# Twice the buffers for the prompt's gathered rows, and two for the gates

## The chip, the cores and the metric

The kernel runs on one core of a Trainium2 chip. The metric is the device time of one launch in microseconds (us). Engines are named as the profile names them: PE (TensorE, matrix products), DVE (VectorE), ACT (ScalarE), POOL (GpSimd) and SP (SyncE, which here only issues transfers). SBUF is the on-chip memory, PSUM the accumulator banks that PE writes, DRAM the memory off the core. Each engine runs its own instructions in order; they meet through semaphores.

## The reference

One encoder layer is applied to a prompt (256 tokens) and to a sample (1024 tokens), both of width 1024, with the same weights. The first half mixes tokens; the second half is a product-key lookup (PEER), cut here to its core:

```python
def peer_chunk(xc):                       # 128 tokens
    q = (xc @ wq).reshape(128, 8, 2, 64)
    sc = einsum('thcd,hcnd->thcn', q, subkeys)          # 2 x 128 scores a head
    s_top, i_top = top_k(sc, 16)
    cand = s_top[:, :, 0, :, None] + s_top[:, :, 1, None, :]
    best, pos = top_k(cand.reshape(128, 8, 256), 16)    # 16 experts a head
    eidx = ...                                          # expert number, 0..16383
    g = softmax(best)
    act = gelu(einsum('td,thkd->thk', xc, u[eidx]))     # 128 rows of u a token
    return einsum('thk,thkd->td', g * act, v[eidx])     # 128 rows of v a token

x = layer_norm(alpha * x + concat(diff_attention(x), fourier_mix(x)) @ w_out)
x = layer_norm(alpha * x + peer(x))
```

## The kernel before

Tokens stand in ten tiles of 128: tiles 0 and 1 are the prompt, 2 to 9 the sample. The lookup is worked in two ways. For five *gather tiles* (the prompt's two, NG_P, and three of the sample's, NG_S) each of the 128 experts of a token is fetched: POOL issues one indirect DMA that brings 128 rows of 4 KB (one for each token of the tile, 512 KB) into a buffer, and DVE multiplies it with the tokens (`u` rows, giving `act`) or adds it weighted (`v` rows). The other five tiles go through all 16384 experts as matrix products on PE, with a dense table of gates that is kept in DRAM (`spread_gates`).

The stages follow each other:

1. The prompt is projected, mixed and normalised. Then PE projects the sample while DVE makes the prompt's expert numbers (`retrieval`).
2. **The prompt's fill.** 512 gathers (2 tiles x 128 experts x `u` and `v`) go through a ring of RING_P = 4 buffers. POOL issues gather n (L525) when DVE has used row n - 4 (`row_used_p`). DVE takes them in order in `fill` (L1319 for `u`, L1330 for `v`) at four places: `fill(FILL_BEFORE)`, 240 rows, ahead of the sample's attention; `fill_unit`, two rows in each of the 32 units of that attention, save for two units that turn `act` into coefficients (unit ACTS_AT_UNIT, when all 256 `u` rows are used); four rows (FILL_HALF) ahead of each of the 16 half tiles of `add_mix`, which adds the output projection to the residual `xn`; and the rest, 148 rows, after the sample's normalisation. At row FILL_BEFORE POOL also makes the table of distances that the sample's attention needs (L496).
3. Retrieval for the other eight tiles, and the spreading of gates to DRAM.
4. **The mixed rounds**, 64 of them (2035 to 3931 us for all but the ends). In a round PE computes the hidden activations of two blocks of 128 experts (e = 0, 1; L1180) and the outputs of the round before (L1197), while DVE works through a written order:

```python
DVE_ORDER = "1 v0 1 v1 * g0 1 l0 1 u0 g1 a u1 1 a l1 1 a 1 a 1 a"
```

Here `1` is one gathered row (L1580, L1591; `*` stands for the rows that are left, 11 to 13 in all), `g` the product of the activations with the gates of the block (L1614), `l` and `u`, `v` the low parts of activations and weights (L1618, L1405), `a` the addition of one tile of outputs from PSUM (L1659). The gates of a block (320 KB) come by SP's `load_gates` (L448) into one buffer, so those of block 1 are asked for when `g0` has used block 0's; SP's other loads of a round, `load_u` (L443) and `load_v` (L451), stand in the same in-order queue.

What sets the order around the change is thus SP's and POOL's program order, the ring's `row_used_p`, and the written orders of DVE. Nothing is scheduled at run time.

Of the kernel before, what the change touches and what calls it, by code (L numbers as in the profile page):

```python
# [39 lines left out]
P = 128  # L40
D = 1024
# [22 lines left out]
RING_P = 4  # L64
FILL_BEFORE, FILL_UNIT, FILL_HALF = 240, 2, 4
ACTS_AT_UNIT = 8
# [27 lines left out]
def build(nc, x, ln_g, ln_b, w_in, lq1, lk1, lq2, lk2, subln_g, w_f, b_f, w_out, ln1_g, ln1_b,  # L94
          wq, skt, pu, ut, pv, ln2_g, ln2_b, dft_sample, dft_prompt, dft_chan, gates, out):
    ctx = ExitStack()
    with ctx:
# [139 lines left out]
        ring_p = [big[:, 0:D], big[:, D:2 * D], qk[:, 0:D], qk[:, D:2 * D]]  # L237
        assert len(ring_p) == RING_P
# [14 lines left out]
        g_in_sb, hid = gate_sb[:, 0:TD], gate_sb[:, TD:2 * TD]  # L253
# [24 lines left out]
        w_qk_in = [sem(f"w_qk_in{m}") for m in range(8)]  # L278
# [5 lines left out]
        wq_in = [sem(f"wq_in{m}") for m in range(8)]  # L284
# [40 lines left out]
        g_in = sem("g_in")  # L325
# [11 lines left out]
        merged_p = sem("merged_p")  # L337
        acts, gacts, coefs = sem("acts"), sem("gacts"), sem("coefs")
# [18 lines left out]
        def _(sp):  # L357
# [18 lines left out]
            for m in range(8):  # L376
                sp.dma_start(w8[:, m], w_in_v[:, :, m * P:(m + 1) * P]).then_inc(w_qk_in[m], 16)
# [13 lines left out]
            for m in range(8):  # L391
                sp.dma_start(wq_p[:, m], wq_v[:, :, m * P:(m + 1) * P]).then_inc(wq_in[m], 16)
# [3 lines left out]
            load_gains(1, ln1_g, ln1_b)  # L396

# [48 lines left out]
            def load_gates(c):  # L446
                sp.wait_ge(gated, c + 1)
                sp.dma_start(g_in_sb, gates[bass.ds(c, 1), :, :].rearrange("a p n -> (a p) n")).then_inc(g_in, 16)  # L448
# [21 lines left out]
            load_gates(2 * NP - 2)  # L470
            load_gates(2 * NP - 1)
# [5 lines left out]
            sp.wait_ge(gated, 2 * NP + 1)  # L477
# [10 lines left out]
        def _(pool):  # L488
# [110 lines left out]
        def _(act_e):  # L599
# [248 lines left out]
            def peer_round(q):  # L848

                def gelu(e):  # L850
                    c = q * 2 + e
                    act_e.wait_ge(h_mm, c + 3)
                    act_e.wait_ge(al_done, c + 2)
                    evac(hid.rearrange("p (h t) -> p h t", h=2),
                         act_psum[e][:, :, 0:HN], ACT.Gelu_apprx_tanh).then_inc(hid_done, 1)

                def gated_hi(e):
                    act_e.wait_ge(gated, q * 2 + e + 2)
# [33 lines left out]
        def _(pe):  # L892
# [157 lines left out]
            def project_queries(k, w):  # L1050
# [28 lines left out]
            for m in range(8):  # L1079
                pe.wait_ge(w_qk_in[m], 16)  # L1080
                project_qk(0, m, 0, S_PROMPT, m)
# [134 lines left out]
        def _(dve):  # L1216
# [95 lines left out]
            def fill(count):  # L1312

                for n in range(filled[0], min(filled[0] + count, 2 * NG_P * NSLOT)):
# [3 lines left out]
                    if v == 0:  # L1318
                        nc.vector.tensor_tensor_reduce(ring_p[k], ring_p[k], y, 1.0, 0.0, ALU.mult, ALU.add,  # L1319
                                                       act_p[:, t, c:c + 1]).then_inc(row_used_p[k], 1)  # L1320
                    else:
# [4 lines left out]
                        if c == 1:  # L1326
                            nc.vector.tensor_scalar(acc, ring_p[k], coef_p[:, t, c:c + 1], None, ALU.mult)\
                                .then_inc(row_used_p[k], 1)
                        else:
                            nc.vector.scalar_tensor_tensor(out=acc, in0=ring_p[k], scalar=coef_p[:, t, c:c + 1],  # L1330
                                                           in1=acc, op0=ALU.mult, op1=ALU.add)\
                                .then_inc(row_used_p[k], 1)
# [75 lines left out]
            def retrieval(t, gathers):  # L1408
# [157 lines left out]
            dve.sem_inc(gated, 1)  # L1566
# [150 lines left out]
```

## Time and profile before

| | us |
|---|---|
| median of 3 runs (lowest, highest) | 4009.83 (4009.61, 4011.13) |
| the profiled execution, its own time | 4012.11 |
| span of that execution, first to last instruction | 4010.3 |
| busy: PE, DVE, POOL, ACT | 3061.0, 3165.8, 1873.1, 1015.0 |
| the chain that ended last: DVE; issue; DMA | 26%; 11%; 10% |
| of it, gates from `spread_gates` | 9% |

Busy shares (PE 76%, DVE 79%) are means over stages with different limits, so the stage has to be chosen first. In the windows a row gives a stretch, then for each engine its busy us and, in brackets, its count of instructions. A timeline row gives start, duration, engine and line, and in square brackets how long the engine stood idle before it and what ended that. A wait row names who waited, for whom, the total, how often and the longest.

### The profile page before, as it was taken

To read this page: it belongs to the slowest core of one execution; us is meant where nothing else is said; L and a number is where in the kernel's file an instruction comes from. 1 tells how busy PE (TensorE), PEld (TensorE's weight loads), DVE (VectorE), ACT (ScalarE), POOL (GpSimd) and SP (SyncE) were. 2 spreads that over 40 slices of the span, in tenths; PEclk is the share of its full clock that TensorE was granted. 3 is DMA by queue.
4 is the path that set the end of the run, shared out by engine and by line. 5 is a ranking of instruction groups with operands and counts; after the bars stand their busy time and mean duration, and the time that the engine had idled before them with its cause. 6 is when DMAs were issued, how large, how long until landed. Compare 5 with 4: busy or idle time off the path is not lost.

```text
span 4010.3 us, 46783 instructions
## 1 busy us (share of the span) xinstructions
PE 3061.0 (76%) x15309; PEld 2408.8 (60%) x15342; DVE 3165.8 (79%) x5559; ACT 1015.0 (25%) x1791; POOL 1873.1 (47%) x1659
## 2 busy tenths in 40 slices
PE   8899960078879001377779999999999999999995
PEld 5544420055448001265568888888888888888884
DVE  4285566699776679867279899988989999988998
ACT  2210100065101000399922222222222222222221
POOL 0005566633446560288744444544444444454450
PEclk9899985599989555699989999999999999999998
DMA  7018878744777750055688888888888888888884
GB/s 257 0 42 282 303 267 267 257 136 154 239 241 266 264 193 0 1 127 126 150 311 292 298 309 296 308 296 304 294 298 299 299 303 294 298 306 302 295 312 144
DMA packets 447389, 945.85 MB, mean 236 GB/s; under 512 B 193424, under 2 KB 220176, under 8 KB 447248
## 3 DMA queue, kind: packets, MB, share of 16 engines
q0 software_dynamic: 184320, 671.17, 48.2%
q1 hardware_dynamic: 262928, 273.12, 21.7%
q8 instruction: 49, 0.80, 0.1%
q14 instruction: 92, 0.75, 0.1%
HBM read 897.00 MB, written 47.19 MB: 235 GB/s over the span
## 4 chain that ended last, share of the span: by engine, by line
DVE 26%; issue 11%; DMA 10%; ACT 3%; PE 1%; DVEq 0%; SPq 0%; POOL 0%; POOLq 0%; ACTq 0%
DMA gate_sb<-spread_gates 9%; DVE wbuf L1580 6%; DVE xln L1659 6%; DVE xln L1591 3%; DVE peer_sb L1591 3%; DVE gate_sb L1614 3%; ACT uh_sb L601 2%; DVE vl_sb L1405 1%; DVE al_sb L1618 1%; DVE peer_sb L1580 1%; DVE gb L1580 1%; PE twin L1197 1%; DMA spread_gates<-big 1%; ACT big L777 1%; ACT big L785 0%
## 5 line engine op out<-in xcount | busy, mean ns | idle before, releaser
L588 POOL DMA_INDIRECT wbuf<-in_pu,idx_sb x288 | 353.6, 1228 | 385.9 <-DVE gate_sb L1580 297.1
L588 POOL DMA_INDIRECT wbuf<-in_pv,idx_sb x288 | 350.9, 1218 | 369.0 <-DVE xln L1591 154.0
L1197 PE MATMUL twin<-vh_sb,ah_sb 128*128 128x512 f32 x1280 | 420.9, 411 | 108.5 <-DVE xln L1659 102.3
L1180 PE MATMUL twin<-xh_sb,uh_sb 128*128 128x320 f32 x2048 | 469.0, 310 | 21.3 <-DVE ul_sb L1405 21.3
L1180 PE MATMUL twin<-xl_sb,uh_sb 128*128 128x320 f32 x2048 | 469.1, 310 | 0.0
L1180 PE MATMUL twin<-xh_sb,ul_sb 128*128 128x320 f32 x2048 | 469.0, 310 | 0.0
L1197 PE MATMUL twin<-vl_sb,ah_sb 128*128 128x512 f32 x1280 | 402.4, 396 | 0.0
L1197 PE MATMUL twin<-vh_sb,al_sb 128*128 128x512 f32 x1280 | 401.7, 396 | 0.0
L1659 DVE TENSOR_TENSOR xln<-xln,twin 128x1024 f32<-128x1024 f32 x320 | 388.8, 1215 | 1.8 <-PE twin L1197 1.4
L575 POOL TENSOR_SCALAR big<-small,big 128x128 f32<-128x128 f32 x320 | 266.7, 843 | 222.4 <-ACT big L601 185.0
L1180 PEld LDWEIGHTS twin<-xh_sb,uh_sb 128*128 128x128 f32 x2048 | 346.9, 189 | 26.6 <-issue 18.9
L1197 PEld LDWEIGHTS twin<-vh_sb,ah_sb 128*128 128x128 f32 x1280 | 229.7, 192 | 209.5 <-DVE xln L1659 169.2
L1580 DVE CUSTOM_DVE_ANT_0 wbuf<-wbuf,peer_sb 128x1024 f32<-128x1024 f32 x288 | 346.6, 1219 | 9.4 <-DMA wbuf<-in_pu,idx_sb 7.1
L1180 PEld LDWEIGHTS twin<-xh_sb,ul_sb 128*128 128x128 f32 x2048 | 344.3, 189 | 0.0
L1180 PEld LDWEIGHTS twin<-xl_sb,uh_sb 128*128 128x128 f32 x2048 | 344.2, 189 | 0.0
L1045 PE MATMUL twin<-gb,qk 64*128 64x128 f32 x256 | 41.2, 344 | 335.0 <-ACT big L601 334.5
L601 ACT ACTIVATE vh_sb<-wbuf 128x1024 fp32r<-128x1024 f32 x128 | 128.7, 1052 | 615.9 <-PE twin L1197 611.9
L1197 PEld LDWEIGHTS twin<-vl_sb,ah_sb 128*128 128x128 f32 x1280 | 244.2, 191 | 54.6
L1197 PEld LDWEIGHTS twin<-vh_sb,al_sb 128*128 128x128 f32 x1280 | 244.1, 191 | 53.9
L525 POOL DMA_INDIRECT big<-in_pv,idx_sb x128 | 161.5, 1262 | 206.0 <-DVE xln L1330 133.6
L525 POOL DMA_INDIRECT big<-in_pu,idx_sb x128 | 160.9, 1257 | 204.2 <-DVE big L1319 126.3
L977 PE MATMUL twin<-qk 64*128 64x512 f32 (+1 forms) x288 | 77.9, 640 | 230.7 <-DVE small L1265 229.3
(223 smaller groups left out, 6196.7 us busy)
## 6 DMA issues: line engine op xcount, KB each, us to landing
wbuf<-in_ut SPq DMA_DIRECT2D x128, 512.0 KB, 6.8
wbuf<-in_pv SPq DMA_DIRECT2D x128, 512.0 KB, 6.0
gate_sb<-spread_gates SPq DMA_DIRECT2D x128, 320.0 KB, 5.6
spread_gates<-wbuf SPq DMA_DIRECT2D x5, 4096.0 KB, 20.8
spread_gates<-big SPq DMA_DIRECT2D x5, 4096.0 KB, 20.8
wbuf<-in_dft_sample SPq DMA_DIRECT2D x4, 2048.0 KB, 15.1
xln<-in_x SPq DMA_DIRECT2D x10, 512.0 KB, 7.4
out_y<-xln SPq DMA_DIRECT2D x10, 512.0 KB, 2.6
```

Source lines behind the costliest of these rows:

```text
L525: pool.indirect_dma_start(ring_p[n % RING_P], None, (pu, pv)[v], bass.IndirectOffsetOnAxis(ap=idx[:, t, c:c + 1], axis=0))\
L575: last = pool.tensor_scalar(hot[:, 0, 4 * (b % 2) + k, :], iota_row, slot_t[:, 0, t:t + 1], slot_t[:, 2, t:t + 1], ALU.is_equal, ALU.mult)
L588: pool.indirect_dma_start(ring[n % RING], None, (pu, pv)[v], bass.IndirectOffsetOnAxis(ap=idx[:, NG_P + g, c:c + 1], axis=0))\
L601: return nc.scalar.activation(dst, src, func, **kw)
L977: last = nc.tensor.matmul(wide[c][:, k:k + w], qkb[b][rows, h, qt * P:(qt + 1) * P], qkb[b][rows, 4 + h, k:k + w], start=True, stop=True)
L1045: last = nc.tensor.matmul(score_bank(t, n)[:, j * NK:(j + 1) * NK], qkb[b][rows, h, a * P:(a + 1) * P], skb[b][rows, h, :], start=True, st ...
L1180: last = nc.tensor.matmul(act_psum[e][:, h, 0:HN], lhs[:, e, k, :], rhs[:, k, h * HN:(h + 1) * HN], start=(k == 0 and rhs is xh and lhs is ...
L1197: last = nc.tensor.matmul(wide[t % 2][:, 512 * h:512 * h + 512], lhs[:, par, e, toks], rhs[:, e, 512 * h:512 * h + 512], start=(e == 0 and ...
L1580: nc.vector.tensor_tensor_reduce(ring[k], ring[k], xcur, 1.0, 0.0, ALU.mult, ALU.add, act[:, c:c + 1]).then_inc(row_used[k], 1)
L1591: nc.vector.scalar_tensor_tensor(out=acc, in0=ring[k], scalar=coef[:, c:c + 1], in1=acc, op0=ALU.mult, op1=ALU.add).then_inc(row_used[k], 1)
L1614: nc.vector.tensor_tensor(hid, hid, g_in_sb, ALU.mult).then_inc(gated, 1)
L1659: nc.vector.tensor_tensor(xn[:, NG + t, :], xn[:, NG + t, :], wide[t % 2][:, :], ALU.add)\
```

## The change

The prompt's ring becomes eight buffers. The four more are, up to row 276 (FILL_TRUNK), the SBUF places of sample tiles 6 to 9 of `xn`, and after that four places in `big` (`ring_late`). Since those tiles are still needed as the residual in `add_mix`, SP stores them to a new DRAM tensor `kept` once PE has transposed them (four stores of 512 KB), and loads them again after the attention; POOL waits for the stores at row 4, and at row 276 for the end of the output transposes (`ot_ev`), whose source lay in the late places. The division of the rows is new: 216 ahead of the attention, 60 in it, 64 in `add_mix`, 172 after; all 256 `u` rows are used at unit 20 instead of 8. A constant (`options`) that lies in the late places is made after the prompt's rows are merged, and DVE waits for it at its first use.

In the mixed rounds the gates of the two blocks get a buffer each. SP asks for both at the start of its iteration, and each block has its own semaphore. Two groups of semaphores are merged into `block_in` to make room (not shown).

```diff
@@ constants @@
-RING_P = 4
-FILL_BEFORE, FILL_UNIT, FILL_HALF = 240, 2, 4
-ACTS_AT_UNIT = 8
+RING_P = 8
+KEPT = 4
+FILL_BEFORE, FILL_UNIT, FILL_HALF = 216, 2, 4
+ACTS_AT_UNIT = 20
+FILL_TRUNK = FILL_BEFORE + FILL_UNIT * (32 - 2)
@@ buffers @@
-        ring_p = [big[:, 0:D], big[:, D:2 * D], qk[:, 0:D], qk[:, D:2 * D]]
-        assert len(ring_p) == RING_P
+        fixed_p = [big[:, 0:D], big[:, D:2 * D], qk[:, 0:D], qk[:, D:2 * D]]
+        ring_trunk = fixed_p + [xn[:, NT - KEPT + k, :] for k in range(KEPT)]
+        ring_late = fixed_p + [big[:, (16 + k) * D:(17 + k) * D] for k in range(KEPT)]
+        def row_p(n):
+            return (ring_trunk if n < FILL_TRUNK else ring_late)[n % RING_P]
-        g_in_sb, hid = gate_sb[:, 0:TD], gate_sb[:, TD:2 * TD]
+        g_in_two = [gate_sb[:, 0:TD], big[:, 8 * TD + 2 * D:9 * TD + 2 * D]]
+        hid = gate_sb[:, TD:2 * TD]
@@ sync @@
             load_gains(1, ln1_g, ln1_b)
+            sp.wait_ge(xt_ev, 2 * NT)
+            for k in range(KEPT):
+                sp.dma_start(kept[k * P:(k + 1) * P, :], xn[:, NT - KEPT + k, :]).then_inc(kept_out, 16)
...
             sp.dma_start(wfull, w_out_v).then_inc(w_out_in, 16)
+            for k in range(RING_P - KEPT, RING_P):
+                sp.wait_ge(row_used_p[k], len(range(k, FILL_TRUNK, RING_P)))
+            sp.wait_ge(kept_out, 16 * KEPT)
+            for k in range(KEPT):
+                sp.dma_start(xn[:, NT - KEPT + k, :], kept[k * P:(k + 1) * P, :]).then_inc(x_in[NT - KEPT + k], 16)
...
             with sp.Fori(0, NP - 1) as q:
-                load_gates(q * 2)
+                for e in range(2):
+                    load_gates(q * 2 + e, e)
                 for e in range(2):
                     sp.wait_ge(ul_done, q * 2 + e + 2)
                     sp.wait_ge(vl_done, q * 2 + e + 1)
                     load_u(q * 2 + (e + 2), e)
-                load_gates(q * 2 + 1)
                 for e in range(2):
                     sp.wait_ge(ul_done, q * 2 + e + 4)
                     load_v(q * 2 + e, e)
@@ gpsimd @@
+                if n == RING_P - KEPT:
+                    pool.wait_ge(kept_out, 16 * KEPT)
+                    pool.sem_inc(slots_free, 1)
+                if n == FILL_TRUNK:
+                    pool.wait_ge(ot_ev, NT)
+                    pool.sem_inc(slots_free, 1)
                 if n >= RING_P:
                     pool.wait_ge(row_used_p[n % RING_P], n // RING_P)
                     pool.sem_inc(slots_free, 1)
-                pool.indirect_dma_start(ring_p[n % RING_P], None, (pu, pv)[v],
+                pool.indirect_dma_start(row_p(n), None, (pu, pv)[v],
...
+            pool.wait_ge(merged_p, NG_P)
             options()
             pool.wait_ge(iota_done, 5)
-            pool.wait_ge(merged_p, NG_P)
@@ vector @@
+                    if t >= NT - KEPT and half == 0:
+                        dve.wait_ge(x_in[t], 32)
                     dve.wait_ge(wo_mm, n + 1)
...
+                        if c == 0:
+                            dve.wait_ge(iota_done, 3 if early else 5)
...
             fill(2 * NG_P * NSLOT)
-            dve.wait_ge(iota_done, 5)
...
-            dve.sem_inc(gated, 1)
+            dve.sem_inc(gated, 2)
...
             def gated_part(q, e):
                 dve.wait_ge(hid_done, q * 2 + e + 3)
-                dve.wait_ge(g_in, q * 32 + 16 * (e + 1))
-                nc.vector.tensor_tensor(hid, hid, g_in_sb, ALU.mult).then_inc(gated, 1)
+                dve.wait_ge(g_in[e], q * 16 + 16)
+                nc.vector.tensor_tensor(hid, hid, g_in_two[e], ALU.mult).then_inc(gated, 1)
```

On POOL, around the table of distances (IOTA) ahead of the sample's attention, the gathers of the prompt's `u` rows stood so before (a row with x2 is two gathers; `big`, `qk` and `xln` are the SBUF blocks in which the buffers lie, `xln` the one with `xn`):

```order
L525 DMA big<-in_pu,idx_sb 128x1024 x2
L525 DMA qk<-in_pu,idx_sb 128x1024 x2
L496 IOTA wbuf 128x1920
L525 DMA big<-in_pu,idx_sb 128x1024 x2
L525 DMA qk<-in_pu,idx_sb 128x1024 x2
```

and stand so now:

```order
L551 DMA big<-in_pu,idx_sb 128x1024 x2
L551 DMA qk<-in_pu,idx_sb 128x1024 x2
L551 DMA xln<-in_pu,idx_sb 128x1024 x4
L516 IOTA wbuf 128x1920
L551 DMA big<-in_pu,idx_sb 128x1024 x2
L551 DMA qk<-in_pu,idx_sb 128x1024 x2
L551 DMA xln<-in_pu,idx_sb 128x1024 x4
```

Eight gathers instead of four go round before a buffer comes again, and four of the eight write into the sample's rows.

On POOL, at the end of the sample's attention, the `v` rows before go on in the pairs of `big` and `qk` of the first fence; around row 276 there stands now:

```order
L551 DMA big<-in_pv,idx_sb 128x1024 x2
L551 DMA qk<-in_pv,idx_sb 128x1024 x2
L551 DMA xln<-in_pv,idx_sb 128x1024 x4
L551 DMA big<-in_pv,idx_sb 128x1024 x2
L551 DMA qk<-in_pv,idx_sb 128x1024 x2
L551 DMA big<-in_pv,idx_sb 128x1024 x6
```

The row `big` x6 is where the ring changes its four places: it holds the late ones and then the next two fixed ones, and its first gather is row 276, which waits for `ot_ev`.

On SP, the loop over the mixed rounds, one iteration (`ISA` is a wait, `REGISTER_ALU` the counting; `gate_sb` and `big` as targets of `spread_gates` are the gates' buffers), before:

```order
L448 ISA
L448 DMA gate_sb<-spread_gates 128x640
L463 REGISTER_ALU
L443 ISA
L443 DMA wbuf<-in_ut 128x1024
L463 REGISTER_ALU
L443 ISA
L443 DMA wbuf<-in_ut 128x1024
L448 ISA
L448 DMA gate_sb<-spread_gates 128x640
L468 REGISTER_ALU
L451 ISA
```

and now:

```order
L468 ISA
L468 DMA gate_sb<-spread_gates 128x640
L467 REGISTER_ALU
L468 ISA
L468 DMA big<-spread_gates 128x640
L463 ISA
L463 DMA wbuf<-in_ut 128x1024
L484 REGISTER_ALU
L463 ISA
L463 DMA wbuf<-in_ut 128x1024
L488 REGISTER_ALU
L471 ISA
```

The second load of gates moved up past the two loads of `u`, from behind them to the start of the iteration, into a buffer of its own.

## Rows read from the trace of the kernel before

**Rows 1.** Page, 2: busy tenths of PE in 40 slices of 100.3 us.

```profile
PE   8899960078879001377779999999999999999995
```

**Rows 2.** Windows of six stretches; columns as in the first line.

```profile
core 0: us, PE busy (x) PEld busy (x) DVE busy (x) ACT busy (x) POOL busy (x), PEclk, DMA share, GB/s
160.00:200.00 40.00, 35.68 (x203) 32.10 (x204) 7.66 (x10) 12.78 (x28) 0.00 (x0) 1.00 0.00 1
301.00:570.00 269.00, 261.36 (x607) 113.77 (x607) 156.86 (x256) 31.17 (x51) 161.04 (x127) 1.00 0.83 284
600.00:700.00 100.00, 0.00 (x0) 0.00 (x0) 63.13 (x103) 0.00 (x0) 67.00 (x52) 0.50 0.81 267
1200.00:1478.00 278.00, 100.39 (x505) 88.17 (x504) 179.65 (x142) 19.83 (x43) 168.56 (x140) 0.69 0.79 263
2035.00:3931.00 1896.00, 1790.77 (x9750) 1582.81 (x9749) 1722.00 (x1958) 431.99 (x509) 919.75 (x756) 0.99 0.86 301
2730.00:2735.00 5.00, 5.00 (x35) 4.91 (x35) 4.98 (x9) 2.09 (x3) 4.35 (x3) 1.00 1.03 405
```

**Rows 3.** Waits, whole span: who waited for whom, us in total, times, longest.

```profile
PE twin L977 <- DVE small L1265: 229.3, 2, 228.7
```

**Rows 4.** Timeline of DVE: both long fills, first row and end; start, us, what, idle before.

```profile
300.99 1.22 DVE L1319 CUSTOM_DVE_ANT_0 big<-big,xln 128x1024 f32<-128x1024 f32 x1
...
793.79 1.16 DVE L1255 TENSOR_SCALAR wbuf<-wbuf 128x1920 f32<-128x1920 f32 x1
...
1187.73 1.28 DVE L1330 SCALAR_TENSOR_TENSOR xln<-big,xln 128x1024 f32<-128x1024 f32 x1
...
1478.61 1.23 DVE L1336 TENSOR_TENSOR xln<-xln,big 128x1024 f32<-128x1024 f32 x1
```

**Rows 5.** DMA queue from 600 to 700 us (packets, MB, share); then landing of L525 there.

```profile
q0 software_dynamic: 7333, 26.71, 80.5%
...
DMA to landing us min/median/max: 4.9/5.6/6.4
```

**Rows 6.** Timeline of DVE, then of POOL, in that stretch.

```profile
602.71 1.23 DVE L1319 CUSTOM_DVE_ANT_0 qk<-qk,xln 128x1024 f32<-128x1024 f32 x1 [0.91 <-DMA qk<-in_pu,idx_sb]
...
605.28 1.23 DVE L1319 CUSTOM_DVE_ANT_0 big<-big,xln 128x1024 f32<-128x1024 f32 x1 [1.34 <-DMA big<-in_pu,idx_sb]
...
602.91 1.84 POOL L525 DMA_INDIRECT qk<-in_pu,idx_sb  x1 [0.30 <-issue]
605.05 0.93 POOL L525 DMA_INDIRECT qk<-in_pu,idx_sb  x1 [0.30 <-issue]
```

**Rows 7.** Timeline after the sample's attention: PE, then DVE.

```profile
1032.06 110.13 PE L1028 MATMUL twin<-wbuf,big 128*128 128x512 f32 x256 [1.03 <-DMA wbuf<-in_w_out]
...
1030.22 1.29 DVE L1330 SCALAR_TENSOR_TENSOR xln<-big,xln 128x1024 f32<-128x1024 f32 x1
...
1039.23 0.69 DVE L1303 SCALAR_TENSOR_TENSOR xln<-xln,twin 128x512 f32<-128x512 f32 x1 [4.13 <-PE twin L1028]
...
1164.49 0.68 DVE L1303 SCALAR_TENSOR_TENSOR xln<-xln,twin 128x512 f32<-128x512 f32 x1
```

**Rows 8.** Timeline of one mixed round: SP, then DVE.

```profile
2702.10 0.33 SPq L448 DMA_DIRECT2D gate_sb<-spread_gates  x1
2706.27 6.47 SPq L451 DMA_DIRECT2D wbuf<-in_pv  x2
2713.27 0.33 SPq L448 DMA_DIRECT2D gate_sb<-spread_gates  x1
...
2708.43 0.83 DVE L1614 TENSOR_TENSOR gate_sb<-gate_sb 128x640 f32<-128x640 f32 x1 [2.33 <-DMA gate_sb<-spread_gates]
```

**Rows 9.** Waits from 2035 to 3931 us.

```profile
DVE gate_sb L1614 <- DMA gate_sb<-spread_gates: 128.0, 57, 3.0
...
PE twin L1197 <- DVE xln L1659: 101.5, 87, 7.8
...
DVE ul_sb L1405 <- ACT uh_sb L601: 38.9, 62, 1.7
```

More of the change, by code:

```diff
@@ L94, in build @@
 def build(nc, x, ln_g, ln_b, w_in, lq1, lk1, lq2, lk2, subln_g, w_f, b_f, w_out, ln1_g, ln1_b,
-          wq, skt, pu, ut, pv, ln2_g, ln2_b, dft_sample, dft_prompt, dft_chan, gates, out):
+          wq, skt, pu, ut, pv, ln2_g, ln2_b, dft_sample, dft_prompt, dft_chan, gates, kept, out):
     ctx = ExitStack()
@@ L277, in build @@
         gain_in = [sem(f"gain_in{k}") for k in range(3)]
-        w_qk_in = [sem(f"w_qk_in{m}") for m in range(8)]
+        block_in = [sem(f"block_in{m}") for m in range(8)]
         w_vf_in = [sem(f"w_vf_in{m}") for m in range(2)]
@@ L283, in build @@
         w_out_in = sem("w_out_in")
-        wq_in = [sem(f"wq_in{m}") for m in range(8)]
         sk_in = sem("sk_in")
@@ L324, in build @@
         v_in = [sem(f"v_in{e}") for e in range(2)]
-        g_in = sem("g_in")
+        g_in = [sem(f"g_in{e}") for e in range(2)]
         uh_done, ul_done = sem("uh_done"), sem("ul_done")
@@ L337, in build @@
         merged_p = sem("merged_p")
+        kept_out = sem("kept_out")
         acts, gacts, coefs = sem("acts"), sem("gacts"), sem("coefs")
@@ L376, in _ @@
             for m in range(8):
-                sp.dma_start(w8[:, m], w_in_v[:, :, m * P:(m + 1) * P]).then_inc(w_qk_in[m], 16)
+                sp.dma_start(w8[:, m], w_in_v[:, :, m * P:(m + 1) * P]).then_inc(block_in[m], 16)
             for t in range(NT_P, NT):
@@ L391, in _ @@
             for m in range(8):
-                sp.dma_start(wq_p[:, m], wq_v[:, :, m * P:(m + 1) * P]).then_inc(wq_in[m], 16)
+                sp.dma_start(wq_p[:, m], wq_v[:, :, m * P:(m + 1) * P]).then_inc(block_in[m], 16)
             sp.wait_ge(ln_in_done, NT)
@@ L444, in load_u, with load_gates @@
                     .then_inc(u_in[e], 16)
-            def load_gates(c):
+            def load_gates(c, e):
                 sp.wait_ge(gated, c + 1)
-                sp.dma_start(g_in_sb, gates[bass.ds(c, 1), :, :].rearrange("a p n -> (a p) n")).then_inc(g_in, 16)
+                sp.dma_start(g_in_two[e], gates[bass.ds(c, 1), :, :].rearrange("a p n -> (a p) n")).then_inc(g_in[e], 16)
             def load_v(c, e):
@@ L469, in _ @@
                     load_v(q * 2 + e, e)
-            load_gates(2 * NP - 2)
-            load_gates(2 * NP - 1)
+            for e in range(2):
+                load_gates(2 * NP - 2 + e, e)
             for e in range(2):
@@ L476, in _ @@
             sp.wait_ge(y_add, ND * NP + ND)
-            sp.wait_ge(gated, 2 * NP + 1)
+            sp.wait_ge(gated, 2 * NP + 2)
             sp.wait_ge(coefs, 2 * NG_S)
@@ L857, in gated_hi @@
                 def gated_hi(e):
-                    act_e.wait_ge(gated, q * 2 + e + 2)
+                    act_e.wait_ge(gated, q * 2 + e + 3)
                     if e == 0:
@@ L1068, in project_queries @@
                     n = 8 * k + m
-                    pe.wait_ge(wq_in[m], 16 * (b + 1))
+                    pe.wait_ge(block_in[m], 16 * (b + 2))
                     if n >= 2:
@@ L1079, in _ @@
             for m in range(8):
-                pe.wait_ge(w_qk_in[m], 16)
+                pe.wait_ge(block_in[m], 16)
                 project_qk(0, m, 0, S_PROMPT, m)
@@ L1318, in fill @@
                     if v == 0:
[L1319 removed]
+                        nc.vector.tensor_tensor_reduce(row_p(n), row_p(n), y, 1.0, 0.0, ALU.mult, ALU.add,
                                                        act_p[:, t, c:c + 1]).then_inc(row_used_p[k], 1)
@@ L1326, in fill @@
                         if c == 1:
-                            nc.vector.tensor_scalar(acc, ring_p[k], coef_p[:, t, c:c + 1], None, ALU.mult)\
+                            nc.vector.tensor_scalar(acc, row_p(n), coef_p[:, t, c:c + 1], None, ALU.mult)\
                                 .then_inc(row_used_p[k], 1)
                         else:
-                            nc.vector.scalar_tensor_tensor(out=acc, in0=ring_p[k], scalar=coef_p[:, t, c:c + 1],
+                            nc.vector.scalar_tensor_tensor(out=acc, in0=row_p(n), scalar=coef_p[:, t, c:c + 1],
                                                            in1=acc, op0=ALU.mult, op1=ALU.add)\
@@ L1406, in weight_lo, with retrieval @@
                     .then_inc(done, 1)
-            def retrieval(t, gathers):
+            def retrieval(t, gathers, early=False):
                 def begin():
@@ L1526, in retrieval @@
                 return out_p + [indices, gates_b]
-            dve.wait_ge(iota_done, 3)
             for t in range(NT_P):
-                for piece in retrieval(t, True):
+                for piece in retrieval(t, True, t < NT_P):
                     piece()
@@ L1534, in _ @@
             attend(1, fill_unit)
+            assert filled[0] == FILL_TRUNK
             add_mix(1, lambda n: fill(FILL_HALF))
             fill(2 * NG_P * NSLOT)
-            dve.wait_ge(iota_done, 5)
             for t in range(NT_P, NG):
-                for piece in retrieval(t, True):
+                for piece in retrieval(t, True, t < NT_P):
                     piece()
@@ L1711 @@
     args.append(nc.dram_tensor("spread_gates", (NK, P, TD), F32, kind="Internal").ap())
+    args.append(nc.dram_tensor("kept_rows", (KEPT * P, D), F32, kind="Internal").ap())
     args.append(nc.dram_tensor("out_y", (T, D), F32, kind="ExternalOutput").ap())
```

4 lines of the change are left out of this document (3 added, 1 removed).

## Prediction

> **What bounds the kernel now.** I read the views in this order: the page's slices for where PE stands idle, the windows of those stretches for which engine is busy instead, the waits for what ended the idleness, and then timelines of the few microseconds in which a row or a round turns over.
>
> The slices show two holes of PE, about 570 to 800 us and 1300 to 1500 us, and from 2000 us on a PE that is nearly full [rows 1]. The first hole ends with one wait of 228.7 us on DVE's first attention step [rows 3]. In the windows of both holes no engine is full: from 600 to 700 us DVE is busy 63 us, POOL 67, the DMA engines 81% [rows 2]. So it is not an engine that bounds the prompt's fill but the round trip of a buffer. A gather lands 5.6 us (median) after its issue [rows 5], the product takes 1.23 us [rows 6], POOL must start again; four buffers share a trip of some 7.7 us, and 52 gathers in 100 us [rows 2] are 1.92 us each.
>
> The mixed rounds, 2035 to 3931 us, are another case: DVE is busy 1722.0 and PE 1790.8 of 1896 us [rows 2]. Of DVE's 174 us without work, 128.0 end with the landing of gates and 38.9 with a copy by ACT; of PE's 105.2, 101.5 end with an addition by DVE [rows 9]. The timeline shows why: SP asks for the second block's gates at 2702.10, just after the first block's product, and the second product waits 2.33 us for them [rows 8].
>
> **The change part by part.** The sum is made against the profiled execution, 4012.1 us (span 4010.3), which is 2.3 above the median.
>
> *Price of a row, R.* With eight buffers the round trip allows 7.7 / 8, about 1 us, and something else decides. DVE needs 1.23, POOL 0.93 + 0.30 [rows 6]. The DMA queue of the gathers was busy 80.5 us for 26.71 MB, 50.9 gathers of 0.524 MB [rows 5]: 1.58 us each if it never stood idle. POOL is the doubtful one. The gather issued at 602.91 took 1.84 us, 0.91 more than the one at 605.05; the first started 0.20 us into DVE's product of 602.71, and the 1.03 us that were left of that product are about what it took longer; the second started with DVE idle, and the product of 605.28, which began inside it, did not delay it [rows 6]. So an issue that falls into a product waits for its end. At one row in 1.6 us POOL can start at the end of each product and be through 1.23 us later, so the two fit, but with little room. I take R = 1.68: the queue's 1.58, the nearest row, and a tenth for three servers of almost one speed that wait for each other. Bounds: 1.58, and 1.92 as now.
>
> The Trainium skill, "SBUF — State Buffer", section "Who interferes with whom", speaks against the change here: a DVE instruction with two SBUF inputs and a GpSimd instruction that reads SBUF exclude each other for the whole instruction. The trace agrees on the issue (1.84 against 0.93) and not on the reverse, since the product takes 1.23 either way. Without the rule R would be 1.58 and the sum 37 us lower; where it bites at every issue is the slow rival below.
>
> *First fill.* Before, 240 rows from 300.99 to 793.79 [rows 4]. After, 216, of which eight have landed during the retrieval: 208 x 1.68 = 349 us. Transfers by SP disturb it up to 570 us: 127 gathers in 269 us [rows 2] are 2.12 each, 0.20 more than the 1.92 of the quiet stretch, together 25 us. With about 7 us for the first product and the last landing the fill ends at 300.99 + 381 = 682. PE's work ahead of the attention ends near 570 [rows 1, 2], so all of it counts: **-112**.
>
> *Attention.* The same two rows a unit, ready in time; twelve units do `u` instead of `v` rows, 1.23 against 1.28 us [rows 4, 6]: **-1**.
>
> *Row 276 and `add_mix`.* DVE now starts on ready rows at 1030.22; the first addition is at 1039.23, the last at 1164.49, while PE's 110.13 us of output projection end at 1142.2 [rows 7]. New is a wait: POOL may issue row 276 only when the output transposes are copied out, just before PE's 1032.06; it lands 5.6 later, and SP's loads of 2.1 MB of kept rows, put behind the output weights, take some 6 us of the DMA engines at 330 GB/s (267 at a share of 0.81 [rows 2]). Behind the waiting row on DVE stand all additions; the first comes at about 1044 instead of 1039, which PE, eight banks ahead, doesn't feel. From there a half tile costs 4 x 1.68 = 6.7 us of rows against PE's 110.13 / 16 = 6.9, so the last addition comes at about 1145: **-20** (bounds: 0 if four rows stay as dear as now, -22 at PE's end). The kept tiles are needed only in the second half of this stretch, some 50 us after their load.
>
> *Stores of the kept rows.* Four, 160 to 200 us, when the DMA share is 0.00 [rows 2]: nothing. If that cover were gone they cost 2.1 MB, 6 us.
>
> *Last fill.* Before, 148 rows in 290.9 us [rows 4], 1.965 each. After, 172, eight of them landed during the normalisation: 8 x 1.2 + 164 x 1.68 = 285: **-6**. The constant that now comes after the merge is first used behind all the searches of a retrieval: nothing.
>
> *Mixed rounds.* The second gates are now asked for beside the first, at 2713.27 for the next round instead of in the middle of that round [rows 8], so the 128.0 us of waiting go. Late next is PE: when DVE no longer holds it up, 105.2 us of idleness are all that can be shortened. Rounds have 11 to 13 rows, and a row is 1.2 us of DVE, so in long rounds PE still waits a little and in short ones DVE does: I take **-95**, nine tenths. Bounds: -105, and -55 if half of the rounds find another wait. Two gate loads and two `v` loads now stand together in the queue; at the new pace the DMA share rises from 0.86 to 0.91, and the row at 2730 shows that 405 GB/s are possible [rows 2].
>
> Sum: -112 - 1 - 20 - 6 - 95 = -234; 4012.1 - 234 = 3778, and 3776 against the median.
>
> **The rivals.** For the fills together the terms are 372 R - 742.
>
> *The ring was not the limit (0.10).* POOL and the DMA queue, at 67% and 81%, may be as full as they get, and R stays 1.92. Then the fills give -28, `add_mix` nothing, the rounds -95: 3886. Against it: the stretches between landing and next issue in which POOL waits for DVE.
>
> *The rounds find another wait (0.10).* The 0.6 us on ACT's copy, or additions that wait for PE, take the place of the gates; fills as forecast: 3871. For it speaks that PE is at 94% there.
>
> *The DMA engines do better (0.06).* 405 GB/s, as at 2730 [rows 2], are 1.29 us a row: fills -262, `add_mix` -22, rounds -95: 3630. The Trainium skill, "DMA: Bandwidth & Descriptors", section "Anatomy of one DMA", gives 2.0 us plus bytes / 436e3 for a DMA, so 1.20 a row once enough are in flight; DVE's 1.23 would then decide, and the estimate by that page is 3608. The trace's landing of 5.6 us is far from its 3.2.
>
> *POOL is shut out (0.04): slower.* With DVE gapless every issue waits for the end of a product, and 1.23 us of POOL don't fit into the 1.15 between two: one gather in two products, R = 2.3. The fills then give +114, `add_mix` 64 x 2.3 = 147 us from the first landing near 1041, +23; in the rounds 13 rows need 29.9 us of POOL, more than a round, so of -95 some -60 are left: +76, 4086. It decides from R = 2.2 on. Against it: a DVE that waits for rows has gaps, in which POOL runs free.
>
> No difference that can be measured has 0.02: it takes two rivals at once.
>
> **How the numbers follow.** The forecast has 0.68, its own range 3720 to 3840 (R from 1.58 to 1.8, rounds -105 to -60). The range for 8 in 10 takes in the first two rivals: 3700 to 3900. A measurement here can tell 0.2% (8 us) from no change. Faster: 0.68 + 0.10 + 0.10 + 0.06 = 0.94; same 0.02; slower 0.04.
>
> **What would show it.** PE's first wait on DVE's attention step falls from 228.7 to about 115 us; gathers stand at 58 to 63 in 100 us where they were 52; the attention starts near 682; one wait of DVE for row 276 of 7 to 12 us near the output projection; the last fill takes about 285 us; no wait of DVE for `spread_gates`, and PE's waits on additions fall below 30 us. Wrong would be: 52 gathers as now, issues of POOL that are 1.8 us throughout, or a new wait of some 2 us in each mixed round.

## The result and the profile after

The changed kernel takes 3630.15 us (median of 4, 3628.35 to 3633.43) against 4010.48 for the kernel before: a ratio of 0.905, 95% interval 0.9034 to 0.9066. The forecast was 3776, with 3700 to 3900 as its range. The direction was right, and the gain is 380 us instead of 234, outside the range.

The page of the changed kernel, in slices of 90.7 us: PE, then the busy share of the DMA engines.

```profile
PE   8899994778991013777699999999999999999995
DMA  8116999547899300565899899989989989998993
```

PE's first hole is one slice long (4) instead of three (6, 0, 0) [rows 1], and in the slices that lie within the two long fills the DMA engines stand at 9. The windows, with the columns of [rows 2]:

```profile
301.00:570.00 269.00, 261.35 (x606) 113.50 (x606) 225.28 (x367) 31.18 (x51) 209.83 (x182) 1.00 1.00 388
500.00:560.00 60.00, 58.62 (x137) 25.62 (x136) 55.79 (x91) 6.66 (x11) 46.11 (x46) 1.00 1.03 409
986.00:1216.00 230.00, 112.74 (x563) 98.90 (x561) 218.35 (x174) 21.40 (x47) 166.87 (x164) 0.76 0.98 377
1773.13:3549.91 1776.78, 1752.43 (x9763) 1579.69 (x9762) 1721.24 (x1960) 432.07 (x509) 931.20 (x757) 1.00 0.91 321
```

From 301 to 570 us POOL issues 182 gathers where it issued 127. In the second row, which has hardly any other transfer in it, it is 46 in 60 us, 1.30 us each, at 409 GB/s; before it was 1.92 at 267. The last row is the loop, from the first round's first product with the gates to that of round 64; before, that stretch was 1898.3 us, from 2035.36 to 3933.68. The wait of [rows 3], PE on DVE's first attention step, is now 49.7 us, where the forecast had about 115:

```profile
PE twin L1003 <- DVE small L1291: 50.4, 2, 49.7
```

The gathers' queue from 500 to 600 us (packets, MB, share of 16 engines) and its landings, as [rows 5]:

```profile
q0 software_dynamic: 10850, 39.51, 99.1%
...
xln<-in_pu,idx_sb POOLq DMA_INDIRECT x36, 7.9
```

Stage by stage, from DVE's timeline as in [rows 4, 7]:

```profile
300.69 1.22 DVE L1347 CUSTOM_DVE_ANT_0 big<-big,xln 128x1024 f32<-128x1024 f32 x1
...
614.49 1.18 DVE L1281 TENSOR_SCALAR wbuf<-wbuf 128x1920 f32<-128x1920 f32 x1
...
831.47 1.28 DVE L1304 SCALAR_TENSOR_TENSOR wbuf<-wbuf,small 128x1024 f32<-128x1024 f32 x1
...
857.50 1.29 DVE L1358 SCALAR_TENSOR_TENSOR xln<-big,xln 128x1024 f32<-128x1024 f32 x1 [8.62 <-DMA big<-in_pv,idx_sb]
...
863.26 0.68 DVE L1331 SCALAR_TENSOR_TENSOR xln<-xln,twin 128x512 f32<-128x512 f32 x1
...
962.97 0.69 DVE L1331 SCALAR_TENSOR_TENSOR xln<-xln,twin 128x512 f32<-128x512 f32 x1 [0.91 <-PE twin L1054]
...
986.22 1.28 DVE L1358 SCALAR_TENSOR_TENSOR xln<-big,xln 128x1024 f32<-128x1024 f32 x1
...
1216.29 1.23 DVE L1364 TENSOR_TENSOR xln<-xln,big 128x1024 f32<-128x1024 f32 x1
```

The attention ends with the product at 831.47 (L1304); before, it ended with this one:

```profile
1012.17 1.28 DVE L1278 SCALAR_TENSOR_TENSOR wbuf<-wbuf,small 128x1024 f32<-128x1024 f32 x1
```

| stage | before | after | change | forecast |
|---|---|---|---|---|
| first fill, first row to attention | 492.8 | 313.8 | -179 | -112 |
| attention | 219.7 | 218.3 | -1 | -1 |
| from DVE's normalised outputs (1030.2; 848.9) to the last addition | 134 | 114 | -20 | -20 |
| last fill | 290.9 | 230.1 | -61 | -6 |
| mixed rounds (loop) | 1898.3 | 1776.8 | -121 | -95 |
| sum (the spans differ by 383.9) | | | -383 | -234 |

Two terms hold to the microsecond, and three, all of them too small in the forecast, make up the miss.

In the rounds SP asks for both gates one after the other, and the second product starts without a wait (SP, then DVE, of one round):

```profile
2460.71 0.33 SPq L468 DMA_DIRECT2D gate_sb<-spread_gates  x1
2461.29 0.33 SPq L468 DMA_DIRECT2D big<-spread_gates  x1
2472.02 2.62 SPq L463 DMA_DIRECT2D wbuf<-in_ut  x2
...
2483.47 0.83 DVE L1643 TENSOR_TENSOR gate_sb<-gate_sb,big 128x640 f32<-128x640 f32 x1
```

What DVE and PE still wait for in the loop, against [rows 9]:

```profile
DVE xln L1688 <- PE twin L1223: 24.0, 26, 1.2
DVE ul_sb L1433 <- ACT uh_sb L627: 20.9, 37, 1.8
...
PE twin L1223 <- DVE xln L1688: 20.5, 21, 5.1
```

### The profile page after: what moved, and what is told of

Same layout as the page of the kernel before. It is cut to its first block, busy times and chain, and to the rows that moved or that the text cites. A ratio compares the mean times of both kernels' runs of the same rounds, so it can differ in the third digit from the quotient of the medians.

```text
span 3626.4 us, 46806 instructions
## 1 busy us (share of the span) xinstructions
PE 3016.8 (83%) x15309; PEld 2399.8 (66%) x15342; DVE 3158.1 (87%) x5559; ACT 1015.4 (28%) x1791; POOL 1809.2 (50%) x1659
## 4 chain that ended last, share of the span: by engine, by line
PE 25%; DVE 18%; issue 8%; ACT 3%; DMA 1%; DVEq 0%; POOL 0%; SPq 0%; POOLq 0%; ACTq 0%
PE twin L1206 12%; PE twin L1223 12%; DVE xln L1688 4%; DVE wbuf L1609 3%; DVE xln L1620 2%; DVE peer_sb L1620 2%; DVE gate_sb L1643 1%; DVE al_sb L1647 1%; ACT uh_sb L627 1%; DVE ul_sb L1433 1%; DMA spread_gates<-big 1%; ACT big L803 1%; DVE vl_sb L1433 1%; DVE peer_sb L1609 0%; ACT big L811 0%
## 5 line engine op out<-in xcount | busy, mean ns | idle before, releaser
L1223 PE MATMUL twin<-vh_sb,ah_sb 128*128 128x512 f32 x1280 | 406.0, 398 | 28.4 <-DVE xln L1688 22.6
L1223 PE MATMUL twin<-vl_sb,ah_sb 128*128 128x512 f32 x1280 | 397.6, 392 | 0.0
L1223 PE MATMUL twin<-vh_sb,al_sb 128*128 128x512 f32 x1280 | 396.5, 391 | 0.0
L1223 PEld LDWEIGHTS twin<-vh_sb,ah_sb 128*128 128x128 f32 x1280 | 233.1, 189 | 97.7 <-DVE xln L1688 51.7
L1223 PEld LDWEIGHTS twin<-vl_sb,ah_sb 128*128 128x128 f32 x1280 | 241.7, 189 | 52.6
L1223 PEld LDWEIGHTS twin<-vh_sb,al_sb 128*128 128x128 f32 x1280 | 241.3, 189 | 52.0
L551 POOL DMA_INDIRECT big<-in_pv,idx_sb x184 | 192.1, 1044 | 167.2 <-issue 57.3
L1071 PEld LDWEIGHTS twin<-gb,qk 64*128 64x128 f32 x256 | 38.9, 248 | 276.8 <-ACT big L627 275.0
L627 ACT ACTIVATE big<-twin 128x512 f32<-128x512 f32 (+1 forms) x226 | 128.9, 599 | 287.2 <-PE twin L955 127.2
```

The lines of the kernel that those rows point to most:

```text
L551: pool.indirect_dma_start(row_p(n), None, (pu, pv)[v], bass.IndirectOffsetOnAxis(ap=idx[:, t, c:c + 1], axis=0))\
L627: return nc.scalar.activation(dst, src, func, **kw)
L1071: last = nc.tensor.matmul(score_bank(t, n)[:, j * NK:(j + 1) * NK], qkb[b][rows, h, a * P:(a + 1) * P], skb[b][rows, h, :], start=True, st ...
L1223: last = nc.tensor.matmul(wide[t % 2][:, 512 * h:512 * h + 512], lhs[:, par, e, toks], rhs[:, e, 512 * h:512 * h + 512], start=(e == 0 and ...
```

## The experiments

The theory was now: with more gathers under way the price of a row falls, from a round trip shared by four to a floor near 1.28 us, which is set by the DMA engines at 409 GB/s, by POOL (0.97 + 0.30) or by DVE (1.23 and 0.08 for the accumulator). The rivals: the new places and order gave the gain, or the mixed rounds gained from the ring.

### gates_only: the kernel before with two buffers for the gates

```diff
-        g_in_sb, hid = gate_sb[:, 0:TD], gate_sb[:, TD:2 * TD]
+        g_in_two = [gate_sb[:, 0:TD], big[:, 8 * TD + 2 * D:9 * TD + 2 * D]]
...
-                load_gates(q * 2)
+                for e in range(2):
+                    load_gates(q * 2 + e, e)
...
-                load_gates(q * 2 + 1)
```

(The semaphores and the last round change with it; not shown.)

> The kernel before with the two buffers for gates alone, its ring of four and its division of rows untouched. If the gain in the mixed rounds is the gates' alone: the loop (first product of gates to that of the last round) falls from 1898 to about 1777 us as in the changed kernel, DVE's 128 us of waiting for spread_gates go, and the time is 4010 - 121 = about 3889. If the ring or its places have a share in the rounds: the forecast's -95 or less, 3915 or more. The fills keep 1.92 us a row.

Measured: 3880.72 us against 4009.21, ratio 0.9683 (0.9667 to 0.9699). The loop, its window:

```profile
2022.27:3799.23 1776.96, 1752.61 (x9762) 1579.67 (x9762) 1721.23 (x1961) 432.00 (x509) 931.50 (x757) 1.00 0.91 321
```

It is the changed kernel's loop to 0.3 us in every column. The rounds' gain of 121 us is the gates' alone. The other 7 us of the 128.5 are a first fill that was 8 us shorter in this execution; why is open.

### flight4, flight5, flight6: eight places, fewer gathers under way

The changed kernel, in which POOL waits until row n - 4 (n - 5, n - 6) is used:

```diff
-                if n >= RING_P:
-                    pool.wait_ge(row_used_p[n % RING_P], n // RING_P)
+                if n >= 4:
+                    pool.wait_ge(row_used_p[(n - 4) % RING_P], (n - 4) // RING_P + 1)
```

> The changed kernel with its eight places, its stores and its division of rows, but POOL waits until row n-4 is used, so that four gathers at most are under way. Theory (the number under way sets the price of a row): quiet rows at 1.92 us again, the fill ahead of the attention ends near 748 us instead of 614, the last fill takes about 335 us instead of 230, the additions 20 us more, the time is about 3890; the gathers' queue is busy about 1.58 us a gather. Rival (the places or the new order gave the gain, not the number): 1.3 us a row and 3630.

> As flight4 with five under way. Theory (a round trip of 7.7 us shared by those under way, down to a floor near 1.3): 7.7 / 5 = 1.54 us a quiet row, time about 3715. The forecast's own theory (a service time of 1.58 in the queue) gives 1.6, about 3735, here and with six; these two are told apart by six.

> As flight4 with six under way. Theory: 7.7 / 6 = 1.28, at the floor: 1.3 us a quiet row, time 3630 to 3650, the queue's busy time down to about 1.31 us a gather. The forecast's service time of 1.58 as a floor that only a full ring of eight lowers: 1.6 us a row, about 3735.

Measured: 3887.24 us (ratio 0.970, 0.9684 to 0.9716) with four, 3762.71 and 3671.04 (one run each) with five and six. The window from 500 to 560 us, four, five and six under way:

```profile
500.00:560.00 60.00, 58.63 (x136) 25.48 (x135) 37.04 (x60) 6.67 (x11) 35.87 (x30) 1.00 0.80 264
```

```profile
500.00:560.00 60.00, 58.63 (x137) 25.60 (x136) 43.36 (x71) 7.00 (x12) 46.02 (x36) 1.00 0.87 302
```

```profile
500.00:560.00 60.00, 58.63 (x137) 25.62 (x136) 52.43 (x85) 6.67 (x12) 46.05 (x42) 1.00 0.98 368
```

| under way | gathers in 60 us | us a gather by GB/s | one issue on POOL | POOL taken, with 0.30 an issue | landing | last fill, 172 rows |
|---|---|---|---|---|---|---|
| 4 | 30 | 1.99 | 1.20 | 44.9 of 60 | 5.4 | 335.9 |
| 5 | 36 | 1.74 | 1.28 | 56.8 | 5.9 | 285.7 |
| 6 | 42 | 1.42 | 1.10 | 58.7 | 6.1 | 250.8 |
| 8 (changed) | 46 | 1.28 | 1.00 | 59.9 | 7.9 | 230.1 |

(The third column is 0.5243 MB, the size of a gather, through the GB/s; the fourth is POOL's busy time through its count.) With four under way the kernel is where gates_only is, 3887 against 3881: the places, the stores, the new order of rows are worth nothing by themselves, and the number under way is worth 257 us. The rival that the new places and order gave the gain is out. With four under way the gathers' queue was busy 80.0% of 60 us for 30 gathers, 1.60 us each; with five, 86.5% for 34.5 (by its MB), 1.50; with six, 98.0% for 42, 1.40:

```profile
q0 software_dynamic: 4329, 15.77, 80.0%
...
q0 software_dynamic: 4976, 18.10, 86.5%
...
q0 software_dynamic: 6052, 22.03, 98.0%
```

So the queue's busy time per gather, the forecast's floor, falls with the number under way. But my own sizes missed as well: the trip is not a constant 7.7 us, and five gave 3763 where the theory had 3715, six 3671 where it had 3630 to 3650. Where the difference went is POOL, 95 and 98% taken with five and six. Its issues are longer there, since products of DVE stand in their way, as in this stretch with five under way:

```profile
532.22 1.22 DVE L1347 CUSTOM_DVE_ANT_0 xln<-xln 128x1024 f32<-128x1024 f32 x1 [0.79 <-DMA xln<-in_pu,idx_sb]
532.54 1.72 POOL L551 DMA_INDIRECT qk<-in_pu,idx_sb  x1 [0.30 <-issue]
...
534.56 0.96 POOL L551 DMA_INDIRECT qk<-in_pu,idx_sb  x1 [0.30 <-issue]
```

The issue at 532.54 starts 0.32 us into a product and takes 1.72; the one at 534.56, 0.15 before the end of the next product (533.48 + 1.23 = 534.71), takes 0.96.

### half_product, tiny_product: DVE taken out of the row

```diff
-    nc.vector.tensor_tensor_reduce(row_p(n), row_p(n), y, 1.0, 0.0, ...
+    nc.vector.tensor_tensor_reduce(row_p(n)[:, 0:512], row_p(n)[:, 0:512], y[:, 0:512], 1.0, 0.0, ...
```

(and so in the three instructions for `v` rows; 0:16 in tiny_product.)

> The changed kernel, but DVE multiplies or adds only the first 512 of a prompt row's 1024 columns (the rest of the row is left out of the result); the gathers bring whole rows. Three servers of a row stand close together: DVE 1.28 us (1.23 and the reading of the accumulator), POOL 0.97 + 0.30, the DMA engines 163 ns x 128 / 16 = 1.31. If the DMA engines are the floor: 1.31 us a quiet row, and the first fill ends within 10 us of 614. If DVE is the floor: the row falls to POOL's 1.23 to 1.27 at most. If POOL's issues are held up by DVE's long products and set the pace: 1.23.

> The changed kernel with products and additions of 16 of the 1024 columns of a prompt row (the rest is left out of the result), whole rows gathered: DVE's hold on POOL is nearly gone. POOL alone would go at 0.93 + 0.30 = 1.23 us a row. If the DMA engines are the floor, their packets of 163 ns give 1.28 to 1.31 us a row at 409 GB/s, and POOL is now and then without a free place. If POOL is the floor with eight under way, the row falls to 1.23 and the engines move 426 GB/s.

Measured: 3595.55 and 3593.53 us (one run each). The window from 500 to 560 us of half_product, then of tiny_product:

```profile
500.00:560.00 60.00, 58.62 (x137) 25.64 (x136) 32.20 (x92) 7.07 (x12) 44.40 (x46) 1.00 1.03 409
```

```profile
500.00:560.00 60.00, 58.62 (x137) 25.46 (x135) 8.44 (x92) 6.66 (x11) 42.32 (x46) 1.00 1.03 409
```

DVE falls from 55.8 to 32.2 and 8.4 us, and still 46 gathers pass at 409 GB/s. DVE is not the floor. Nor is POOL, whose issues in tiny_product stand at 1.28 us though 0.94 + 0.30 is 1.24:

```profile
531.26 0.94 POOL L551 DMA_INDIRECT xln<-in_pu,idx_sb  x1 [0.35 <-issue]
532.54 0.94 POOL L551 DMA_INDIRECT xln<-in_pu,idx_sb  x1 [0.34 <-issue]
```

It waits 0.04 us longer than the 0.30 that an issue otherwise has, and in these 60 us four of its issues wait for a free place, 4.3 us in all, since a gather now lands only after 9.2 us. With eight under way the floor is the DMA engines: 0.5243 MB at 409 GB/s is 1.28 us. POOL's 1.24 stands close below it. The 35 us that half_product gains on the changed kernel lie elsewhere: 8 up to the end of the first fill, 17 in the attention and the additions, where DVE is the bound or near it, and 9 in the last fill. There the changed kernel has a stretch in which POOL, the DMA engines and DVE are out of step: some issues begin early in a product and wait for its end (the one at 1107.66 took 1.89 us, beside the product of 1107.45):

```profile
1100.00:1170.00 70.00, 1.86 (x16) 1.67 (x15) 60.90 (x49) 1.59 (x2) 54.84 (x50) 0.53 0.98 359
```

An issue takes 1.10 us as with six under way, POOL is full (54.84 + 50 x 0.30 = 69.8 of 70 us), and the engines move 359 GB/s, 1.46 us a row. It begins after a pause of POOL of 2.58 us ahead of 1098.40, whose cause is open. SP's loads are not the reason: they moved 0.52 MB in the whole last fill. In half_product the like stretch, 25 us earlier, moves 403 GB/s.

### half_bytes, half_both, tiny_both: the DMA engines taken out

```diff
-                pool.indirect_dma_start(row_p(n), None, (pu, pv)[v],
+                pool.indirect_dma_start(row_p(n)[:, 0:512], None, (pu, pv)[v].rearrange("e (h d) -> (e h) d", h=2),
```

(half_both and tiny_both have the edits of half_product and tiny_product besides; half_bytes scales the products by 0.01, and they still take 1.23 us.)

> Whole products, gathers of 2 KB a token (half of each row is stale, and the u products are scaled by 0.01). DVE 1.28 and POOL 1.27 are left: 1.28 us a quiet row with hardly a wait of DVE for rows if these two fit beside each other; about 2.3 us if an issue of POOL must wait for the end of a product whenever DVE never pauses (the rival of the forecast in which POOL is shut out). In the stretch up to 570 us, where SP's loads run beside it, 1.28 as well, since the DMA engines then have room.

> Half the product and gathers of 2 KB a token instead of 4 KB (the second half of each row is left out, and the rows are others). DMA engines about 0.66 us, DVE 0.7 us, POOL unchanged: what is left is POOL's pace, 0.93 + 0.30 = 1.23 us a row, if its cost goes by the 128 rows; 0.7 us if it goes by the bytes.

> As tiny_product with gathers of 2 KB a token: neither DVE nor the DMA engines can limit it. Theory (POOL's issue is 0.93 + 0.30, and what came on top with half products, 1.40 us a row, was waiting for products of 0.69 us): 1.23 us a row. Rival (a gather of 2 KB rows costs POOL more by itself): 1.40 again.

Measured: 3651.70, 3591.70 and 3539.03 us (one run each). The window from 500 to 560 us in this order:

```profile
500.00:560.00 60.00, 58.62 (x136) 25.48 (x135) 45.33 (x75) 7.26 (x12) 49.03 (x37) 1.00 0.55 155
```

```profile
500.00:560.00 60.00, 58.35 (x135) 25.11 (x133) 30.11 (x86) 7.58 (x13) 46.90 (x44) 1.00 0.67 188
```

```profile
500.00:560.00 60.00, 58.62 (x137) 25.60 (x136) 9.51 (x98) 6.66 (x11) 45.40 (x48) 1.00 0.74 211
```

The same gathers of 2 KB a token cost 1.62, 1.36 and 1.25 us with products of 1.23, 0.69 us and next to nothing, and POOL is full in all three: 49.03 + 37 x 0.30 = 60.1, 46.90 + 44 x 0.30 = 60.1, 45.40 + 48 x 0.30 = 59.8. One issue takes 1.33, 1.07 and 0.95. So the issue's own price is 0.95, and the rest is waiting for products; a gather of 2 KB rows is not dearer in itself. (half_both's 1.36 lay above the 1.23 that were expected, for these waits.) In half_bytes half the bytes make the whole kernel slower, 3652 against 3630: its first fill takes 352.5 us instead of 313.8, and there the product no longer ends when POOL is about to issue:

```profile
529.24 1.23 DVE L1347 CUSTOM_DVE_ANT_0 big<-big,xln 128x1024 f32<-128x1024 f32 x1 [0.20 <-DMA big<-in_pu,idx_sb]
530.16 1.13 POOL L551 DMA_INDIRECT xln<-in_pu,idx_sb  x1 [0.30 <-issue]
```

In the changed kernel it does: DVE has a row ready at the end of each product, POOL's issue begins 0.16 to 0.18 us before that end, and both turn over every 1.28 us (DVE, then POOL):

```profile
580.83 1.23 DVE L1347 CUSTOM_DVE_ANT_0 xln<-xln 128x1024 f32<-128x1024 f32 x1
581.98 0.08 DVE L1347 DVE_READ_ACCUMULATOR2_ANT big<- 128x1 f32 x1
582.10 1.22 DVE L1347 CUSTOM_DVE_ANT_0 xln<-xln 128x1024 f32<-128x1024 f32 x1
...
581.88 0.98 POOL L551 DMA_INDIRECT xln<-in_pu,idx_sb  x1 [0.30 <-issue]
583.16 0.97 POOL L551 DMA_INDIRECT xln<-in_pu,idx_sb  x1 [0.30 <-issue]
```

My 1.28 for half_bytes was right only for the last fill, in which DVE is gapless (1.25 us a row in the median; 215.4 us in all against the changed kernel's 230.1), and wrong for the first, at 1.62. The rival's 2.3 was not met either. So the same two servers meet well in one fill and badly in the other; what sets that was not tested.

### mix5, mix5_again, after_again: one more row ahead of each half tile

```diff
-FILL_BEFORE, FILL_UNIT, FILL_HALF = 216, 2, 4
+FILL_BEFORE, FILL_UNIT, FILL_HALF = 216, 2, 5
```

> The changed kernel with five rows instead of four ahead of each half tile of the output's addition: 16 rows move from the last fill (1.34 us each, -21 us) into a stretch of 114 us in which DVE is busy 94 of 100 and PE 99.9 of 100. The 16 rows of 1.24 us are 20 us of DVE, of which some 6 fill its idle time: the stretch grows by about 14. Net -7 us, 3623. If DVE's additions release PE's banks later and PE's stretch grows by the whole 20 us: no gain, 3629.

> The changed kernel once more, on the chip and in the call of the next: 3630 us within 0.2%.

> mix5 once more beside the changed kernel, since 3620 against 3630 came from two calls: 5 to 10 us below the changed kernel if the 16 rows that were moved are worth half of their 21 us, no difference if the two calls differed by that much.

Measured: 3620.18 us (5 runs, 3614.39 to 3623.37), ratio 0.9026 (0.9011 to 0.9040). Once more, side by side: 3619.94 (ratio 0.9027, 0.9014 to 0.9039) against 3629.25 of the changed kernel (0.9055, 0.9042 to 0.9067). The intervals don't overlap; mix5 beats both kernels, by 9.3 us or 0.26% of the changed one. The additions and the last fill, of the changed kernel (after_again), then of mix5_again:

```profile
846.00:982.50 136.50, 127.53 (x319) 62.03 (x320) 120.73 (x125) 4.85 (x10) 76.53 (x72) 0.95 0.94 329
984.33:1218.37 234.04, 112.57 (x562) 98.76 (x560) 218.30 (x174) 21.40 (x47) 173.79 (x164) 0.75 0.98 370
```

```profile
846.00:998.80 152.80, 128.22 (x333) 62.98 (x334) 141.06 (x146) 5.50 (x11) 90.62 (x88) 0.92 0.97 352
1000.60:1204.91 204.31, 110.57 (x553) 97.22 (x551) 198.45 (x158) 20.98 (x46) 148.51 (x148) 0.79 0.98 383
```

The additions grow by 16 us (14 were expected) and the last fill shrinks by 30 (21 were). Some of the 30 is whether the servers are in step: the last fill took 230.1 and 234.0 us in two executions of the changed kernel, 214.0 and 204.3 in two of mix5, whose engines moved 361 GB/s in the first and 410 in the second from 1120 to 1180 us. PE ends the output projection as early as before (850.37 + 111.83 = 962.2; 961.0 in after_again) and then stands idle 21.0 us where it stood 5.9, since DVE's last addition comes at 977.4 instead of 961.1:

```profile
983.17 1.94 PE L1089 MATMUL twin<-ident,xln 128*128 128x128 f32 x8 [20.97 <-issue]
```

DVE and no longer PE ends this stretch, which bounds what more such rows could bring.

## Why the prediction was wrong

**The step that failed is the price of a row**: "I take R = 1.68: the queue's 1.58, the nearest row, and a tenth for three servers of almost one speed that wait for each other." Both parts of it failed. The 1.58 was the queue's busy time divided by its gathers [rows 5], taken as what the engines need "if it never stood idle". flight4 to flight6 and the changed kernel show that this quotient is 1.60, 1.50, 1.40 and 1.31 with 4, 5, 6 and 8 under way: a busy queue is not a working one. The trace's packet records show the same before the change. From 600 to 700 us a 4 KB packet took 159 ns in the median but 197 in the mean, a tenth of them over 275; with eight under way, from 500 to 600 us, the median is 162, the mean 163, and 99 in 100 are below 173. A gather is 128 packets on 16 engines, 8 each, so the median alone said 8 x 159 = 1.27 us. The tenth of a microsecond for waiting was nothing where the three servers are in step (1.28 to 1.30 us a row from 500 to 560 us), and more than that where they are not (1.46 from 1100 to 1170 us).

By the two stages R came out as (313.8 - 25 - 7) / 208 = 1.35 in the first fill, by the forecast's own terms, and (230.1 - 8 x 1.2) / 164 = 1.34 in the last. Its formula 372 R - 742 gives -240 with 1.35, which is what the two fills gave. So for the fills the mechanism and the accounting held, and R was mis-sized, by 0.33. The quiet rows are at 1.28 to 1.30; what is above that lies in the first fill mostly at its start (269 GB/s from 301 to 330 us), and in the last in the stretch out of step.

The forecast's own range, "3720 to 3840 (R from 1.58 to 1.8, rounds -105 to -60)", does not come out of its terms either: with its other terms as they stand they give 3730 to 3856. The measured 3630 lies outside both.

The rule of the Trainium skill's "SBUF — State Buffer", section "Who interferes with whom", was weighed by [rows 6] and found true for the issue alone. The runs bear it out on the issuing side: with the DMA engines taken out it is the bound, 1.62 against 1.25 us, and with five and six under way it has a large share. The changed kernel escapes most of it, since its products end as the issues begin.

**The DMA engines do better**, the rival with 0.06, is what happened to the row: 1.29 us and 3630 were its numbers. That its time came out to the microsecond is luck: its fills gave -262 and measured -240, its rounds -95 and measured -121. It had its row at 405 GB/s [rows 2], and this row should have been preferred to a quotient from a queue that waits. The Trainium skill's "DMA: Bandwidth & Descriptors", section "Anatomy of one DMA", gives 436e3 bytes per us; the measured ceiling of these gathers is 409 GB/s, 94% of it. The 3.2 us that its fit gives for a gather by itself (an estimate) are met by no run here: it is 5.4 with four under way and 7.9 with eight.

**First fill.** The step's other parts held: SP moved 10.56 MB from 301 to 500 us, 26 us at 409 GB/s against the 25 that were named, and all of the gain counts, as PE's wait on the attention shows. It ended at 614, not 682.

**Attention, row 276 and the additions, stores.** As forecast: -1, -20, and the first row comes at 300.69 as before (300.99), so the stores cost nothing. DVE waits 8.62 us for row 276 (7 to 12 were named), the first addition comes 12 us after PE's start, and PE doesn't feel it. That PE ends this stretch, as the forecast had it, is why the cheaper rows gave no more here.

**Last fill.** -61 instead of -6 by the same R.

**Mixed rounds.** "I take -95 ... Bounds: -105": measured -121, beyond the bound. The 128 us of waiting for gates went, and PE's wait for additions fell from 101.5 to 20.5; what is new is 24.0 us of DVE waiting for PE, late next as forecast. The bound was wrong because it let PE's busy time stand: for the same matmuls that fell by 40.7 us, from 1793.1 to 1752.4, and the idle time by 80.8 (105.2 to 24.4). The records of the two traces show two causes of about that size together. The granted clock stood at its lower level, 1.2 GHz, for 41.0 us of the loop before, in ten stretches, and for 6.8 us in one stretch after; against the same matmuls at the full clock this cost some 18 us before and 2 after. And a pause costs more than its idle time. At the full clock the first product of an output group (L1197, now L1223) adds 228 ns to PE's busy time in the median; right after a pause its record is 499 ns long, all of it busy. Before, 147 of them added more than 1.3 times the median, 38.7 us beyond it in all; after, 71, and 16.7 us. The two differences, 16 and 22 us, make 38 of the 40.7. gates_only has the same 71 and 16.7.

**POOL is shut out.** Not here. Its mechanism is real, but 2.3 us a row was reached in no window above; with eight under way the worst was 1.62.

## What to carry to other kernels

The busy share of a DMA queue that is starved of requests is no service time: look at its median packet, or at the highest GB/s that any stretch of the trace reaches, before taking it for a floor. A ring's round trip grows as more is under way, so the price of a row has to be followed server by server (issuer, engines, consumer) to the next one that is full. And where the issuer and the consumer hold each other up, what counts is when they meet: a shorter transfer can make the loop slower. Idle time is no upper bound of a gain either, where a pause also lengthens records that count as busy.

## What the runs showed of the hardware

- A queue can be 98.0% busy at 368 GB/s and 99.1% at 409: the share says little near its end.
- An indirect gather's issue on POOL is 0.94 to 0.95 us for 128 rows whether the rows have 2 or 4 KB, and a further 0.30 lies between two issues.
- Halving the bytes of each gather took its landing from 7.9 to 3.7 us and the kernel from 3630 to 3652 us (one run).
- With two loads of 320 KB issued 0.58 us apart in each round the loop was 121 us shorter; the DMA share there rose from 0.86 to 0.91, as the pace did.
- The same gathers of the same kernel went at 409 GB/s in step with DVE and at 359 out of step, within one fill.
